# Last combine divided anew: first gathered row on VectorE, second on TensorE, bias on GpSimd

**Profiler page.** The page is one execution under the profiler, slowest core; times in us unless marked ns, Lnnn a source line. Parts: engine busy times, 40 slices in busy tenths (PEclk is TensorE's granted clock), DMA queues, the critical chain, the costliest instruction groups (busy, mean ns, idle before and its releaser), DMA issues. The chain is left out here.

```text
span 2622.4 us, 40200 instructions
## 1 busy us (share of the span) xinstructions
PE 2365.0 (90%) x15128; PEld 1223.3 (47%) x15128; DVE 1150.1 (44%) x2864; ACT 700.4 (27%) x1424; POOL 275.1 (10%) x405
## 2 busy tenths in 40 slices
PE   7999979867998999999599999788789899999977
PEld 3555545555554443333255555455645544333323
DVE  3444446644765122322345554566457531222225
ACT  2555444423211000000044555344222110000011
POOL 1111009200000200000000000570000020000001
PEclk9999979988998999999799999899889899999988
DMA  9476147441312549999553322663332252799956
GB/s 331 168 249 231 58 114 206 108 134 61 146 45 109 193 167 386 419 420 416 217 195 108 100 66 60 174 182 79 120 126 88 104 200 84 306 420 420 420 237 259
DMA packets 244252, 519.80 MB, mean 198 GB/s; under 512 B 67927, under 2 KB 151967, under 8 KB 218697
## 3 DMA queue, kind: packets, MB, share of 16 engines
q1 hardware_dynamic: 199656, 393.42, 41.7%
q0 software_dynamic: 23984, 82.60, 8.7%
q10 hardware_dynamic: 20416, 41.16, 4.1%
HBM read 386.05 MB, written 131.04 MB: 197 GB/s over the span
## 5 line engine op out<-in xcount | busy, mean ns | idle before, releaser
L493 PE MATMUL pj_zp<-pj_w,pj_xT 128*128 128x512 f32 (+1 forms) x1280 | 504.2, 541 | 3.6 <-DMA pj_w<-in_w_in 2.8
L2153 PE MATMUL op_bank<-ex_wgu,ex_xT 128*32 128x512 f32 x3072 | 344.9, 601 | 11.7 <-DMA ex_wgu<-in_e_up 5.9
L493 PEld LDWEIGHTS pj_zp<-pj_w,pj_xT 128*128 128x128 f32 x1280 | 225.3, 192 | 202.1 <-issue 193.9
L2041 PE MATMUL op_bank<-op_wout,op_hT 128*128 128x512 f32 x512 | 234.3, 617 | 1.5 <-issue 1.5
L2084 PE MATMUL op_bank<-op_wpg,op_hT 128*128 128x512 f32 x512 | 226.9, 602 | 0.0
L2153 PEld LDWEIGHTS op_bank<-ex_wgu,ex_xT 128*32 128x32 f32 x3072 | 98.1, 111 | 221.4 <-issue 210.3
L2173 PE MATMUL op_bank<-ex_wd,ex_hT 128*32 128x512 f32 x1536 | 174.7, 595 | 1.5 <-DVE ex_y L2612 1.5
L2617 DVE TENSOR_TENSOR ex_h<-ex_sil,op_bank 128x256 f32<-128x256 f32 x48 | 20.2, 421 | 342.0 <-ACT ex_sil L2314 342.0
L2314 ACT ACTIVATE ex_sil<-op_bank 128x256 f32<-128x256 f32 x48 | 18.4, 384 | 558.6 <-PE op_bank L2153 558.6
L2041 PEld LDWEIGHTS op_bank<-op_wout,op_hT 128*128 128x128 f32 x512 | 100.6, 200 | 123.3 <-issue 120.9
L2084 PEld LDWEIGHTS op_bank<-op_wpg,op_hT 128*128 128x128 f32 x512 | 98.9, 194 | 123.4 <-issue 123.2
(11 more groups left out here) (430 smaller groups left out, 3342.4 us busy)
## 6 DMA issues: line engine op xcount, KB each, us to landing
ex_wgu<-in_e_gate SPq DMA_DIRECT2D x64, 1024.0 KB, 11.3
ex_wgu<-in_e_up SPq DMA_DIRECT2D x64, 1024.0 KB, 14.1
ex_wd<-in_e_down SPq DMA_DIRECT2D x64, 1024.0 KB, 15.1
h<-scratch_XR SPq DMA_DIRECT2D x48, 512.0 KB, 15.0
scratch_YR<-ex_y ACTq DMA_DIRECT2D x48, 512.0 KB, 8.1
scratch_XR<-pj_zero POOLq DMA_DIRECT2D x41, 512.0 KB, 8.2
pj_w<-in_w_in SPq DMA_DIRECT2D x8, 2048.0 KB, 17.6
pc_ckv<-in_cache_ckv SPq DMA_DIRECT2D x256, 64.0 KB, 1.9
```

Of the source, the lines that this page charges most:

```text
L493: last = pe.matmul(zp[c % ZB][:, 0:cn], xT[:, t % 2, k, :], w[:, k, c0:c0 + cn], start=(k == 0), stop=(k == KC - 1), skip_group_check=True)
L2041: last = pe.matmul(op[n][:, :], hT[:, t, c, :], wout[:, c, n * 512:(n + 1) * 512], start=(c == 0), stop=(c == KC - 1))
L2153: last = pe.matmul(gu[q % 2][part], xT[:, q % 2, c, part], wgu[s][:, :, c, :], start=(c == 0), stop=(c == KC - 1), skip_group_check=True)
```

**Old kernel.**

| | before |
|---|---|
| time, median of three runs | 2628.98 us (2623.26 to 2629.95) |
| time of the profiled execution | 2624.26 us |
| its span, first to last instruction | 2622.4 us |
| mean granted TensorE clock | 0.946 |
| busy share: TensorE, VectorE, ScalarE, GpSimd | 90%, 44%, 27%, 10% |
| last stage, first load issued to the end of the span | 2549.6 to 2622.4 us |

**Computes.**

```python
    moe = hier_moe(h1.reshape(B * L, D), ...).reshape(B, L, D)   # weighted sum of the rows of each token's TOP_K = 2 experts
    ple = jnp.einsum('blp,pd->bld', p, w_pe) * jax.nn.sigmoid(jnp.einsum('bld,de->ble', h1, w_pg))
    out = layer_norm(DN_ALPHA * h1 + moe + ple, ln2_g, ln2_b)

def layer_norm(x, g, b):
    xf = x.astype(jnp.float32)
    mu = jnp.mean(xf, -1, keepdims=True)
    var = jnp.mean(jnp.square(xf - mu), -1, keepdims=True)
    return ((xf - mu) * lax.rsqrt(var + LN_EPS) * g + b).astype(x.dtype)
```

**Change tried.** VectorE multiplies the first gathered row by its weight and adds it to the base, in place, one tile ahead of the tile whose variance it takes. TensorE then sums two products in place of three: the diagonal of the second weight times the second gathered row, and the identity times the mixed base. ScalarE builds one diagonal matrix for each tile, not two. The bias goes from VectorE to GpSimd, which starts on it when it has issued all gathers.

```diff
-        diag = ph.sb("fi_diag", [P, 2, NT, P])
+        diag = ph.sb("fi_diag", [P, NT, P])
...
             @block.gpsimd
...
+                pool.wait_ge(gains, 32)
+                for t in range(NT):
+                    pool.wait_ge(gained, t + 1)
+                    pool.tensor_tensor(o[:, t % 4, :], o[:, t % 4, :], b[:, :], ALU.add).then_inc(o_ready, 1)
...
             @block.tensor
             def _(pe):
-                pe.wait_ge(diag_ready, 2 * NT)
+                pe.wait_ge(diag_ready, NT)
                 for t in range(NT):
-                    pe.wait_ge(loaded[t], 16)
+                    pe.wait_ge(gathered[t], 32)
                     if t >= 4:
                         pe.wait_ge(scaled, t - 3)
                     for n in range(2):
-                        pe.matmul(acc[t % 4][:, n * 512:(n + 1) * 512], ident[:, :], base[:, t, n * 512:(n + 1) * 512], start=True, stop=False)
-                    pe.wait_ge(gathered[t], 32)
+                        pe.matmul(acc[t % 4][:, n * 512:(n + 1) * 512], diag[:, t, :], r2[:, t, n * 512:(n + 1) * 512], start=True, stop=False)
+                    pe.wait_ge(mixed, t + 1)
                     for n in range(2):
-                        for k, r in ((0, r1), (1, r2)):
-                            last = pe.matmul(acc[t % 4][:, n * 512:(n + 1) * 512], diag[:, k, t, :], r[:, t, n * 512:(n + 1) * 512],
-                                             start=False, stop=(k == 1))
-                        last.then_inc(summed, 1)
+                        pe.matmul(acc[t % 4][:, n * 512:(n + 1) * 512], ident[:, :], base[:, t, n * 512:(n + 1) * 512], start=False, stop=True).then_inc(summed, 1)
...
             @block.vector
...
+                def mix(t):
+                    dve.wait_ge(loaded[t], 16)
+                    dve.wait_ge(gathered[t], 32)
+                    dve.scalar_tensor_tensor(base[:, t, :], r1[:, t, :], w_tok[:, 0, t:t + 1], base[:, t, :], ALU.mult, ALU.add).then_inc(mixed, 1)
...
                     dve.tensor_tensor(o[:, s, :], o[:, s, :], g[:, :], ALU.mult).then_inc(gained, 1)
-                    dve.wait_ge(gained, t + 1)
-                    dve.tensor_tensor(o[:, s, :], o[:, s, :], b[:, :], ALU.add).then_inc(o_ready, 1)
-
+
+                mix(0)
                 for t in range(NT):
+                    if t + 1 < NT:
+                        mix(t + 1)
                     sum_and_variance(t)
                     if t:
                         gain(t - 1)
...
             @block.scalar
             def _(act):
                 for t in range(NT):
-                    for k in range(2):
-                        act.activation(diag[:, k, t, :], ident[:, :], ACT.Copy, scale=w_tok[:, k, t:t + 1]).then_inc(diag_ready, 1)
+                    act.activation(diag[:, t, :], ident[:, :], ACT.Copy, scale=w_tok[:, 1, t:t + 1]).then_inc(diag_ready, 1)
```

More of the change, by code:

```diff
@@ L2667, in combine_last @@
         stored = [ph.sem(f"stored{i}") for i in range(4)]
-        zeroed, diag_ready, summed, stat_steps = (ph.sem(n) for n in ("zeroed", "diag_ready", "summed", "stat_steps"))
+        zeroed, diag_ready, mixed, summed, stat_steps = (ph.sem(n) for n in ("zeroed", "diag_ready", "mixed", "summed", "stat_steps"))
         var_ready, sqrt_done, rs_ready, scale_ready, scaled, gained, o_ready = (
```

**After the run.** The edit hardly moved the run time (+0.34%).

| | before | after |
|---|---|---|
| time, median of six runs | 2628.37 us (2623.26 to 2629.95) | 2635.28 us (2628.03 to 2638.11) |
| ratio to before, 95% interval | | 1.0034 [1.0020, 1.0047] |
| span of the profiled execution | 2622.4 us | 2633.4 us |
| last stage, first base load issued to end of span | 2549.59 to 2622.4: 72.8 us | 2550.55 to 2633.4: 82.9 us |
| mean granted TensorE clock | 0.946 | 0.947 |

The change makes the kernel slower: the medians are 6.9 us apart, and the ratio, with its interval, says 9 us (5 to 12 us), a third of a per cent. The lengths of the last stage in the two profiled executions show where: it is 10.1 us longer, and it begins within 1 us of where it began before.

What follows compares the result with a forecast made beforehand. VectorE was to replace TensorE as the last stage's limit, at about 4.45 us a tile. Savings of 5.6, 1.3 and 1.2 us less 1.5 us net 6.6 us: 2629.0 becomes 2622.4 us, range 2614.5 to 2629.0.

Steps and rivals of the forecast that it cites:

- fits into a tile's 4.45 us: Last stage: GpSimd's bias for 1024 columns, estimated at 2.5 to 2.9 us, fits within VectorE's time for a tile.
- the first gathered rows end the first wait: Start of the last stage: nothing can start earlier, as the first gather still ends the first wait.
- TensorE drops out as the limit: Last stage: four of twelve passes leave TensorE, 5.15 becomes 3.43 us a tile, and VectorE becomes the limit.
- VectorE needs 4.45 us a tile: Last stage: VectorE's own 4.40 us, less the bias of 1.23, plus a multiply-add of 1.28 us.
- 5.6 us for the intervals: Last stage: eight intervals between tiles save 0.70 us each.
- 1.3 us for the multiply-add: Last tile: no multiply-add stands ahead of it, which saves 1.3 us more.
- the previous tile's bias leaves the path to the last store: End of the last stage: VectorE no longer does that bias before the last store, saving 1.2 us.
- GpSimd's bias lengthens the end by about 1.5 us: End of the chain: GpSimd's last bias takes 2.5 to 2.9 us, about 1.5 us more than VectorE's 1.23.
- The strongest way to slower: Last stage: waiting TensorE held at lower clock, 6.5 us a tile, 11 us lost, near 2639 us; chance of slower 0.08.

**Why the prediction was wrong.**

The prediction was 2622.4 us, 6.6 us under the kernel before, with a range up to 2629.0 us, and it gave a slower kernel a chance of 0.08. The kernel took 2635.28 us and came out slower, by a ratio of 1.0034 [1.0020, 1.0047].

**The main cause.** VectorE's instructions with two input tensors in SBUF (the on-chip working memory; TensorE's accumulators lie apart from it) stand still while GpSimd adds the bias; this is called the hold below. The one-column shift, which reads the mean and the reciprocal root, is issued just behind GpSimd's start; it took 2.33 us where it took 0.16 us before, in seven of the nine tiles, and one multiply-add of 1.28 us took 2.71 us. That is 7 x 2.17 + 1.43 = 16.6 us on the path that sets the end. The last stage would have been about 7 us shorter than before without the hold and was 10.1 us longer with it, a difference of 17 us. The 7 us rest on the run in which GpSimd had no bias to add: its stage took 63.4 us, a last GpSimd bias would add 2.3 us, and the kernel before took 72.8 us.

**The step that failed** is the one that said GpSimd's bias "fits into a tile's 4.45 us", VectorE's forecast time for a tile, and so put its effect on VectorE at nothing. The time fits: the addition took 2.34 us, a little under the estimated 2.5 to 2.9 us. What failed is the unspoken half, that the two engines can work through a tile side by side: of the 2.34 us of a late tile's addition VectorE stood still for 2.17 us, and the tile took 6.41 us. The kernel before also has GpSimd tensor-tensor instructions beside VectorE work, in the attention stage, and there the trace shows no hold (timeline, kernel before):

```profile
394.01 2.09 POOL L1293 TENSOR_TENSOR cv_u<-cv_cch 128x256 f32<-128x256 f32 x3 [5.16 <-DMA cv_b<-scratch_Z]
...
394.86 0.30 DVE L1177 TENSOR_TENSOR at_s<-at_s,at_mask 128x128 f32<-128x128 f32 x1 [3.84 <-PE at_s L1119]
...
395.20 1.09 DVE L1179 TENSOR_REDUCE at_mx<-at_s 128x1 f32<-128x896 f32 x1
```

But that VectorE addition reads one of its tensors from an accumulator, the attention scores, and the maximum reads only those. In both stretches in which GpSimd does such work (394 to 478 us and 1674 to 1757 us) each of these VectorE additions took 0.30 us, and no VectorE instruction there reads two SBUF tensors. So the kernel before showed that a tensor-tensor instruction as such is not held, and it gave no price for one with two SBUF inputs. The Trainium skill states the rule, in "SBUF — State Buffer", section "Who interferes with whom": a VectorE instruction with two SBUF inputs contends with a GpSimd instruction that reads SBUF, and whichever issues second is blocked until the other is done. By that rule the shift waits for the rest of a 2.34 us addition, and the trace agrees: the shift ended at 2612.48 us, GpSimd at 2612.47 us. In these runs VectorE always came second, and GpSimd's additions both read and wrote SBUF, so they do not show that it is the reading that counts, nor what happens in the other order.

**What showed it.** With GpSimd's bias left out and all else kept, a tile took 4.24 us from gain to gain in place of 6.41 us, although VectorE and TensorE shared the sum as in the changed kernel, and the kernel ran at 0.9973 [0.9961, 0.9985] of the kernel before. With the bias back on VectorE, which then has 1.22 us more to do, a tile took 5.50 us, still less than 6.41 us. With the shift rewritten to read one tensor and one scalar, at the same place, it took 0.21 us beside the running addition, the same as before GpSimd's first addition, and the hold went to the next instruction with two tensors, the multiply-add, 3.27 us. With that multiply-add also moved out of GpSimd's way, all nine biases stayed on GpSimd, a tile took 4.65 us, and the kernel was level with the one before (0.9995 [0.9983, 1.0007]).

**The other steps, point by point.**

- That the first gathered rows end the first wait: right, 13.21 us after the first load against 13.16 us.
- That TensorE drops out as the limit: right; its passes per tile went from twelve to eight and it waited 12.9 us for the multiply-add.
- That VectorE needs 4.45 us a tile: nearly right where GpSimd is silent (4.24 us), but the first three intervals are set by the gathers, 5.0 to 5.1 us each. In the kernel before, TensorE's 5.15 us a tile had hidden that. By luck the two errors about cancel: up to the gain of the last tile but one the run without the bias was 6.9 us shorter than the kernel before, where the forecast had 5.6 us for the intervals and 1.3 us for the multiply-add that the last tile does not have ahead of it.
- That the previous tile's bias leaves the path to the last store, 1.2 us: right; from the last gain but one to the last gain the run without the bias took 2.76 us, the kernel before 4.01 us.
- That GpSimd's bias lengthens the end by about 1.5 us: mis-sized but small, 2.34 against 1.23 us is 1.1 us.
- The strongest way to slower that it named, TensorE held at the lower clock, is not what happened, though the clock did move. In the windows of the changed kernel (length, busy us and count of each engine, then granted clock, DMA share and GB/s) the later stretch has a mean of 0.68. From 2585 to 2605 us, before it, TensorE had been busy for 2.3 to 3.7 of each 5 us:

```profile
core 0: us, PE busy (x) PEld busy (x) DVE busy (x) ACT busy (x) POOL busy (x), PEclk, DMA share, GB/s
2595.00:2600.00 5.00, 3.24 (x8) 1.14 (x6) 4.90 (x8) 0.49 (x2) 2.34 (x1) 1.00 0.08 32
2605.00:2610.00 5.00, 2.67 (x3) 1.17 (x4) 4.93 (x8) 1.41 (x2) 1.06 (x1) 0.68 0.26 105
```

  Within it, from 2607 to 2610 us, the granted clock was 0.50, the 1.2 GHz level, and four passes took 3.39 us (from 2607.33 us) where they took 1.99 us at the full clock of 2.4 GHz. They ended at 2610.72 us, and VectorE wanted their sum at 2613.60 us, so it cost nothing.

**What to carry to other kernels.**

Before work moves to GpSimd, list what VectorE does in the time it will run: instructions that read two SBUF tensors, however small, wait for GpSimd's addition to end, and those that read an accumulator, and one-column steps with a single tensor, ran on here; a long instruction with a single SBUF tensor was not tried. Put the GpSimd operation beside the second kind, and write small steps with one tensor and a scalar. If an order without collisions can't be found, price GpSimd's work as VectorE time; here that order only brought the kernel level with the old one.

**What the runs showed of the hardware.**

- A held instruction is recorded as busy: VectorE is "busy" 4.9 of every 5 us in the late stage of the changed kernel, and 2.17 us of each 6.41 us tile are the hold. A mean of 1845 ns for one column gives it away.
- However small the held instruction is, it waits for what is left of GpSimd's: one column ended 0.01 us after GpSimd. The 1024-column instructions that were held ended 1.08 to 1.09 us after it: the multiply-adds that took 2.71, 3.27 and 1.51 us, and the gains of 1.63 and 1.91 us. GpSimd's addition took 2.34 to 2.35 us in all these kernels, and 2.34 us also for the last tile of the changed kernel, when VectorE had nothing left to do: of the two only VectorE was held, and it was always the later one.
- GpSimd issuing gathers did not hold VectorE: in the changed kernel a gather's issue ran on GpSimd from 2568.86 us for 1.01 us, and the multiply-add that started beside it at 2568.87 us took its usual 1.28 us.
- A one-column tensor-scalar with one SBUF tensor took 0.21 us beside GpSimd's addition and 0.21 us before the first addition; the two-tensor form took 0.16 us without GpSimd's addition. The same section of the Trainium skill names tensor-scalar among the instructions that can, under conditions, take a second port and so contend; for one column in float32 no hold of that size shows here.
